# Gate values summed in 2, 4, 4, 4 and 2 contraction chunks, and the order of work at the end of an attention head

**Trace summary.** The page is one execution under the profiler, slowest core; times in us unless marked ns, Lnnn a source line. Parts: engine busy times, 40 slices in busy tenths (PEclk is TensorE's granted clock), DMA queues, the critical chain, the costliest instruction groups (busy, mean ns, idle before and its releaser), DMA issues.

```text
span 1714.4 us, 23907 instructions; the slowest of 8 cores (1692.2 to 1714.4 us)
## 1 busy us (share of the span) xinstructions
PE 1665.1 (97%) x8648; PEld 795.8 (46%) x8648; DVE 627.5 (37%) x1186; ACT 395.3 (23%) x684; POOL 115.0 (7%) x221
## 2 busy tenths in 40 slices
PE   6999999999999989999999999999999999999997
PEld 2444555555555444444444444444444444444443
DVE  1772121211112345555455534431131221311586
ACT  2200100001001545565455522401101111011000
POOL 3100000000000000000000010011010010100000
PEclk9999999999999999999999999999999999999999
DMA  9987155444463965577645462446556464441831
GB/s 137 175 167 139 58 99 99 89 90 89 89 118 66 212 99 134 126 152 161 147 106 119 98 110 44 80 69 110 92 90 115 80 123 80 72 83 37 260 145 74
DMA packets 80721, 190.07 MB, mean 111 GB/s; under 512 B 12704, under 2 KB 42016, under 8 KB 74720
## 3 DMA queue, kind: packets, MB, share of 16 engines
q0 software_dynamic: 31248, 110.18, 39.3%
q1 hardware_dynamic: 49360, 78.36, 15.5%
HBM read 273.09 MB, written 25.59 MB: 174 GB/s over the span
## 4 chain that ended last, share of the span: by engine, by line
PE 90%; DMA 6%; DVE 2%; issue 1%; POOL 0%; DVEq 0%; ACT 0%; SPq 0%; ACTq 0%; POOLq 0%
PE ps L564 34%; PE ps L604 10%; PE ps L762 10%; PE ps L619 10%; PE ps L772 6%; PE ps L659 3%; PE ps L644 3%; PE ps L548 3%; PE ps L540 3%; DMA R_P<-sel_scr 2%; PE ps L612 2%; PE ps L530 2%; PE ps L522 2%; DMA R_P<-rec_scr 1%; PE ps L680 1%; DMA rec_scr<-rq 1%
## 5 line engine op out<-in xcount | busy, mean ns | idle before, releaser
L564 PE MATMUL ps<-R_XT,R_P 128*128 128x512 bf16 x3072 | 707.2, 381 | 3.0 <-DVE R_P L1108 3.0
L564 PEld LDWEIGHTS ps<-R_XT,R_P 128*128 128x128 bf16 x3072 | 298.9, 98 | 347.5 <-issue 9.3
L879 ACT ACTIVATE R_P<-ps 128x512 bf16<-128x512 f32 (+2 forms) x320 | 163.1, 556 | 58.9 <-PE ps L644 53.7
L762 PE MATMUL ps<-R_Y,R_P 128*128 128x512 bf16 x768 | 168.4, 379 | 0.0
L619 PE MATMUL ps<-R_MG,R_P 128*128 128x512 bf16 x768 | 168.1, 379 | 0.0
L604 PE MATMUL ps<-R_P,R_Y 128*128 128x384 bf16 x1024 | 167.7, 326 | 0.0
L914 ACT ACTIVATE R_P<-ps 128x512 f32<-128x512 f32 x96 | 57.3, 597 | 418.4 <-PE ps L564 418.4
L1145 DVE TENSOR_TENSOR R_P<-R_P 128x512 bf16<-128x512 bf16 (+2 forms) x336 | 117.4, 371 | 62.1 <-ACT R_P L879 44.5
L1244 DVE TENSOR_TENSOR rden<-ps,R_P 128x512 f32<-128x512 f32 x32 | 22.1, 692 | 320.4 <-PE ps L762 320.1
L604 PEld LDWEIGHTS ps<-R_P,R_Y 128*128 128x128 bf16 x1024 | 100.2, 98 | 67.1
L659 PE MATMUL ps<-R_P,R_MG 128*128 128x512 bf16 (+3 forms) x432 | 116.4, 313 | 11.6 <-DVE R_P L1145 8.1
(11 more groups left out here) (122 smaller groups left out, 1092.2 us busy)
## 6 DMA issues: line engine op xcount, KB each, us to landing
R_P<-wA POOLq DMA_DIRECT2D x96, 512.0 KB, 6.1
R_P<-xc POOLq DMA_DIRECT2D x8, 1536.0 KB, 14.4
R_P<-wbr POOLq DMA_DIRECT2D x48, 256.0 KB, 4.9
R_MG<-kT_scr SPq DMA_DIRECT2D x8, 1024.0 KB, 14.3
R_MG<-v_scr SPq DMA_DIRECT2D x8, 1024.0 KB, 16.3
kT_scr<-R_P SPq DMA_DIRECT2D x8, 768.0 KB, 3.8
v_scr<-R_P SPq DMA_DIRECT2D x16, 384.0 KB, 3.1
R_Y<-wA POOLq DMA_DIRECT2D x8, 512.0 KB, 17.7
```

The lines of the kernel that those rows point to most:

```text
L564: i = h.matmul(PS[bank_of[name]][:, :], lhsT=ws[sl][:, kc, :], rhs=xT[:, kc, half * 512:(half + 1) * 512], start=kc == 0, stop=kc == 15)
L762: i = h.matmul(PS[b][:, :], lhsT=wbr_sb[fc % 2][br][:, kc, :], rhs=Y[:, br * 8 + kc, half * 512:(half + 1) * 512], start=kc == 0, stop=kc ...
L879: h.activation(out=pT[k % 8][:, 0:w], in_=PS[banks.of("s", hd, ui)][:, 0:w], func=AF.Exp, scale=SCALE_A).then_inc(act_exp.handle, act_exp. ...
```

**Starting point.**

| what | value |
|---|---|
| time, median of 3 runs | 1717.13 us (1716.58 to 1719.83) |
| the profiled execution's own time | 1715.98 us |
| span of that execution, slowest core (3) | 1714.4 us |
| spans of cores 0 to 7 | 1692.2, 1711.1, 1696.6, 1714.4, 1712.5, 1693.0, 1709.1, 1692.2 us |
| mean granted TensorE clock, cores 0 and 3 | 0.996 and 0.991 of full speed |
| TensorE matmul (PE) busy | 1665.1 us, 97% of the span |
| VectorE (DVE), ScalarE (ACT), GpSimd (POOL) busy | 627.5, 395.3, 115.0 us |
| share of the chain of waits that is TensorE, DMA, VectorE | 90%, 6%, 2% |

**Reference program.**

```python
proj = x @ w_in
q_a, k_a, v_a, z_a, u_g, v_g, z_g, q_c, z_c, g_logit = split(proj)
# A: causal attention over the own block of 256 keys and the 3 past blocks
#    with the highest q . mean(k_block), 8 heads of 128
y_a = _moba_attention(q_a, k_a, v_a) * silu(z_a)
# B: u * (w_causal @ layer_norm(gelu(v)) + b_s), 8 groups of 128 channels
y_g = _spatial_gating(u_g, v_g, w_s, b_s, ln_v_g, ln_v_b) * silu(z_g)
# C: attention to 256 memory tokens, 4 heads of 256
y_c = _memory_attention(q_c, mem_k, mem_v) * silu(z_c)
gates = sigmoid(g_logit)
merged = gates[0] * (y_a @ w_branch_attn) + gates[1] * (y_g @ w_branch_sgu) + gates[2] * (y_c @ w_branch_mem)
x = layer_norm(2 ** 0.25 * x + merged @ w_out)
```

**Change tried.** The gate values are summed in groups of 2, 4, 4, 4 and 2 chunks. In attention: the next head's block scores are computed at unit 27 of a head and its blocks chosen at units 30, 33 and 36; finish of a head's second half moves to unit 10 of the next head, and finish of the first half ahead of invert_sums of the second; u and mix come ahead of z; keys and values of the next head are loaded after the first half's sums and not at the end of the head before; three of the eight mask loads are issued ahead of the second half's reciprocals.

```diff
--- before.py
+++ after.py
@@ -270,7 +270,7 @@
             W += [("q", 0, wA[0])] * (c == 7) + [("mk", c, wmk[c]), ("mv", c, wmv[c])]
         W += [("z", 0, wA[24]), ("zg", 0, wA[48]), ("u", 0, wA[32])]
         for h in range(1, 8):
-            W += [("q", h, wA[h]), ("zg", h, wA[48 + h]), ("z", h, wA[24 + h]), ("u", h, wA[32 + h])]
+            W += [("q", h, wA[h]), ("zg", h, wA[48 + h]), ("u", h, wA[32 + h]), ("z", h, wA[24 + h])]
         for c in range(4):
             W += [("qc", 2 * c + i, wA[56 + 2 * c + i]) for i in range(2)] + [("zc", 2 * c + i, wA[64 + 2 * c + i]) for i in range(2)]
         for fc in range(16):
@@ -282,6 +282,8 @@
             slot_of[n, c], before_of[n, c], last_of[sl] = sl, last_of.get(sl), (n, c)
 
         KV_ON_ACT = lambda t, half: (t + half) % 2 == 0
+
+        VG_PARTS = [(0,), (1, 2), (3, 4), (5, 6), (7,)]
 
         PIECES = [[slice(w * j, w * j + w) for j in range(2048 // w)] for w in [1024] * 7 + [512]]
         O_ORDER = [(tt, q) for tt in range(2) for q in range(3)] + [(0, 3), (1, 3)] + [(tt, q) for tt in range(2, 8) for q in range(4)]
@@ -307,7 +309,7 @@
                     e.wait_ge(l_vg[1][7])
                 h.dma_start(out=wk_sb[hd], in_=wA[8 + hd]).then_inc(l_wk[hd].handle, l_wk[hd].up(by=16))
             for half in range(2):
-                e.wait_ge(pe_proj, "vg", 3, 7, half)
+                e.wait_ge(pe_proj, "vg", 4, 7, half)
                 for j in range(2):
                     ks = slice(8 * j, 8 * j + 8)
                     s = l_va[half][j]
@@ -334,7 +336,7 @@
                     stream(("mk", g - 1), ("mv", g - 1))
             stream(("q", 0), ("mk", 7), ("mv", 7), ("z", 0), ("zg", 0), ("u", 0))
             for hd in range(1, 8):
-                stream(("q", hd), ("zg", hd), ("z", hd), ("u", hd))
+                stream(("q", hd), ("zg", hd), ("u", hd), ("z", hd))
 
             def load_wbr(fc):
                 for br in range(3):
@@ -438,8 +440,6 @@
             load_vh(0)
             for g in range(3, 8):
                 load_mask(0, g)
-            load_kt(1)
-            load_vh(1)
 
             def turn_sums(hd, half):
 
@@ -459,19 +459,23 @@
                     l_rec[half].handle, l_rec[half].up(hd, by=16))
 
             for hd in range(8):
+                nxt = hd + 1
                 turn_sums(hd, 0)
+                if nxt < 8:
+                    if hd >= 1:
+                        e.wait_ge(pe_att, "pv", hd - 1, NU // 4 - 1)
+                    load_kt(nxt)
+                    load_vh(nxt)
                 hand_round(hd, 0)
                 turn_sums(hd, 1)
-                if hd + 1 < 8:
-                    store_sel(h, e, hd + 1)
+                if nxt < 8:
+                    store_sel(h, e, nxt)
+                    for g in range(3):
+                        load_mask(nxt, g)
                 hand_round(hd, 1)
-                if hd + 1 < 8:
-                    for g in range(8):
-                        load_mask(hd + 1, g)
-                e.wait_ge(pe_att, "pv", hd, NU // 4 - 1)
-                if hd + 2 < 8:
-                    load_kt(hd + 2)
-                    load_vh(hd + 2)
+                if nxt < 8:
+                    for g in range(3, 8):
+                        load_mask(nxt, g)
 
             e.wait_ge(pe_proj, "g2", 15, 1)
             for tt in range(6):
@@ -505,30 +509,31 @@
 
 
 
-            def vg_bank(four, tt, half):
-                who = (act_vg, tt, half) if four == 0 else (dve_vg, four, tt, half)
-                return banks.take(e, ALL8, ("vg", four, tt, half), who)
-
-            for four in range(4):
-                for i in (2 * four, 2 * four + 1):
+            def vg_bank(part, tt, half):
+                who = (act_vg, tt, half) if part == 0 else (dve_vg, part, tt, half)
+                return banks.take(e, ALL8, ("vg", part, tt, half), who)
+
+            for part, pairs in enumerate(VG_PARTS):
+                k0, k1 = 2 * pairs[0], 2 * pairs[-1] + 1
+                for i in pairs:
                     for ks in ([(0,), (1,)] if i == 0 else [(2 * i, 2 * i + 1)]):
                         n = ks[0] if i == 0 else i + 1
                         e.wait_ge(l_xo[n])
                         e.wait_ge(l_vg[0][n])
                         for tt in range(8):
-                            if ks[0] == 4 * four:
-                                vg_bank(four, tt, 0)
+                            if ks[0] == k0:
+                                vg_bank(part, tt, 0)
                             for kc in ks:
-                                m = h.matmul(PS[tt][:, :], lhsT=xT[:, kc, tt * 128:(tt + 1) * 128], rhs=wB[:, 0, kc, :], start=kc == 4 * four, stop=kc == 4 * four + 3)
-                            if ks[-1] == 4 * four + 3:
-                                m.then_inc(pe_proj.handle, pe_proj.up("vg", four, tt, 0))
-                for i in (2 * four, 2 * four + 1):
+                                m = h.matmul(PS[tt][:, :], lhsT=xT[:, kc, tt * 128:(tt + 1) * 128], rhs=wB[:, 0, kc, :], start=kc == k0, stop=kc == k1)
+                            if ks[-1] == k1:
+                                m.then_inc(pe_proj.handle, pe_proj.up("vg", part, tt, 0))
+                for i in pairs:
                     e.wait_ge(l_vg[1][i])
                 for tt in range(8):
-                    vg_bank(four, tt, 1)
-                    for kc in range(4 * four, 4 * four + 4):
-                        m = h.matmul(PS[tt][:, :], lhsT=xT[:, kc, tt * 128:(tt + 1) * 128], rhs=wB[:, 1, kc, :], start=kc == 4 * four, stop=kc == 4 * four + 3)
-                    m.then_inc(pe_proj.handle, pe_proj.up("vg", four, tt, 1))
+                    vg_bank(part, tt, 1)
+                    for kc in range(k0, k1 + 1):
+                        m = h.matmul(PS[tt][:, :], lhsT=xT[:, kc, tt * 128:(tt + 1) * 128], rhs=wB[:, 1, kc, :], start=kc == k0, stop=kc == k1)
+                    m.then_inc(pe_proj.handle, pe_proj.up("vg", part, tt, 1))
 
 
             for hd in range(8):
@@ -691,21 +696,21 @@
                         proj((3,), *early, 0, range(4 * ui, 4 * ui + 4))
                     elif 6 <= ui < 22:
                         proj((3,), *early, 1, range(ui - 6, ui - 5))
+                    elif ui == 27 and nxt < 8:
+                        block_scores((3,), nxt)
                     if ui >= LAG:
                         pv(hd, ui - LAG)
                 for n in range(LAG):
                     proj(SCORES, *late, 0, range(4 * n, 4 * n + 4))
                     pv(hd, NU - LAG + n)
-                if nxt < 8:
-                    block_scores(SCORES, nxt)
                 proj(SCORES, *late, 1)
                 if nxt < 8:
+                    transpose_sel(SCORES, nxt)
+                    proj(SCORES, "u", nxt, 0)
+                    mix(SCORES, nxt)
+                    proj(SCORES, "u", nxt, 1)
                     proj(SCORES, "z", nxt, 0)
-                    transpose_sel(SCORES, nxt)
                     proj(SCORES, "z", nxt, 1)
-                    proj(SCORES, "u", nxt, 0)
-                    proj(SCORES, "u", nxt, 1)
-                    mix(SCORES, nxt)
 
 
             def score_c(hc, half, mt):
@@ -793,7 +798,7 @@
             for half in range(2):
                 for tt in range(8):
                     v = gv[:, tt, half * 512:(half + 1) * 512]
-                    e.wait_ge(dve_vg, 3, tt, half)
+                    e.wait_ge(dve_vg, 4, tt, half)
                     h.activation(out=v, in_=v, func=AF.Gelu_apprx_tanh).then_inc(act_proj.handle, act_proj.up("vg", tt, half))
             for hd in range(8):
                 if hd >= 4:
@@ -886,10 +891,10 @@
                     break
                 e.wait_ge(dve_mix, hd, 1, "y")
                 gated("zg", nxt, szg, AF.Silu)
+                gated("u", nxt, gu, AF.Gelu_apprx_tanh)
                 if hd >= 1:
                     e.wait_ge(dve_fin, hd - 1, 1, "y")
                 gated("z", nxt, sz[nxt % 2], AF.Silu)
-                gated("u", nxt, gu, AF.Gelu_apprx_tanh)
 
             def zc_in(c):
                 hc = c // 2
@@ -953,16 +958,16 @@
         def dve_program(h):
             e = Engine(h)
             h.memset(onesb[:], 1.0).then_inc(dve_c.handle, dve_c.up("ones"))
-            for four in range(1, 4):
+            for part in range(1, 5):
                 for half in range(2):
                     for tt in range(8):
                         v = gv[:, tt, half * 512:(half + 1) * 512]
-                        e.wait_ge(pe_proj, "vg", four, tt, half)
-                        if four == 1:
+                        e.wait_ge(pe_proj, "vg", part, tt, half)
+                        if part == 1:
                             e.wait_ge(act_vg, tt, half)
                         else:
-                            e.wait_ge(dve_vg, four - 1, tt, half)
-                        h.tensor_tensor(out=v, in0=PS[banks.of("vg", four, tt, half)][:, :], in1=v, op=ALU.add).then_inc(dve_vg.handle, dve_vg.up(four, tt, half))
```

(30 more changed lines are left out.)

**Outcome.** Change in run time: -1.2%.

The changed kernel took 1698.38 us against 1718.11 us before (medians of runs in turn on one chip); the ratio is 0.9879, with a 95% interval of 0.9862 to 0.9896. In some executions the cores of a die show a lower granted clock and take longer: the median of 1698.38 us takes in one of them (2032.98 us), the three others took 1696.15 to 1699.82 us, and all ratios and intervals go by undisturbed executions alone.

What follows compares the result with a forecast made beforehand. TensorE, busy for 97% of the span, was taken as the bound, so only waits and lost clock could be won: 3 (start) + 13 (head waits) + 7 (clock) = 23 us; predicted 1693 us, range 1684 to 1706.

Steps and rivals of the forecast that it cites:

- 3 us at the start: Start, gate-value sums: 16 matmuls of chunks 0 and 1 run inside TensorE's second wait; gain about 3 us.
- 13 us of waits in the heads: Heads: waits of 17 us, less 2 for added VectorE work and a remainder of 2, give about 13 us.
- 7 us of clock: Heads: mean granted clock 0.98 lost about 9 us of 460; with fewer waits 7 come back.
- The diagonal-mask wait: Heads: TensorE's 3.3 us of waits for the diagonal mask were expected to stay.
- the early choice of blocks: Heads: choosing blocks ahead of the head's end, one of three moves expected to remove mixed and mask waits.
- not about 2: Heads: a remainder of 2 us of waits was expected to stay, subtracted in reaching about 13 us.
- a wait of 4.1 us: Start: TensorE's second wait, for chunks 2 and 3, to be filled by 16 matmuls of about 3.5 us.
- nearly keep pace: Start: with 16 matmuls run inside the second wait, the loads then nearly keep pace; gain about 3 us.
- The way it could have been slower: Heads: VectorE's selection and finish among masks hold TensorE up 5 us in each of seven heads; 1725 us; slower 0.06.
- the 2 us: Heads: work added to VectorE inside the loop costs TensorE about 2 us.
- the gain of the mixed wait: Between heads: nearly all of the 9.0 us that TensorE waits behind mixed's first addition was expected to go.
- that of the mask waits: Heads: most of TensorE's 8.1 us of waits for masks was expected to go.

**Why the prediction was nearly right, and what it misread.**

The prediction was 1693 us, a gain of about 24 us, and 1698.38 us were measured, a gain of 19.7 us (ratio 0.9879, 0.9862 to 0.9896). Its sum was 3 us at the start, 13 us of waits in the heads and 7 us of clock: 23 us, which would give 1694 us. The runs showed about 0, 14.3 and 5.7 us.

**The main cause.** Between two heads the kernel before had two waits that fed on the same queue: the next score matmul waited for a PSUM bank that mixed frees, and mixed (the gating branch's work on VectorE) stood behind finish (the multiplication of the head's output by the reciprocal sums), which waited for reciprocals on their way through DRAM; and the masks of the next head were loaded behind those reciprocals, with 2 MB of keys and values landing among them. The change moves finish away from mixed and the large loads away from the masks, and it takes both. With finish moved alone the kernel took 1715.44 us (ratio 1.0, 0.9982 to 1.0018): mixed was free, and the waits for masks rose from 4.8 to 11.1 us, as a mean of the 8 cores. With the loads moved alone it took 1777.47 us, since the reciprocals' 2 KB store then took 9 to 12 us on the slowest core behind three mask loads and the scores waited 75.9 us for mixed. With both it took 1700.2 us (0.988 to 0.9917). With the whole change but all loads at their old place it took 1711.69 us (0.9965 to 0.9989), and with only keys and values there 1705.07 us (0.9904 to 0.9945). Everything else in the change is together worth 2 to 3 us, which these intervals do not tell from nothing.

**Waits between the heads: the size was right.** Predicted: about 13 us less. On the slowest core TensorE's waits in the heads went from 23.4 to 9.1 us, 14.3 less. This was made up a little differently. The diagonal-mask wait, 3.3 us, was forecast to stay and went, because z now stands between mix and the first scores: with both moves but z ahead of u as before it was 4.5 us on every core. The prediction also counted the early choice of blocks among what frees the masks. With that put back at the head's end the kernel took 1699.87 us (0.9895 to 0.993) and waited for masks for 0 to 3.4 us, though 11.3 us of other waits in that kernel may have given the masks time. Nothing in the runs shows that the early choice gains anything. Of the mask waits 5.2 us stayed, not about 2; 3.5 of them are one wait at the first boundary that the chain shows, where the reciprocals' store took 13.87 us and the last five masks are issued behind it:

```profile
616.42 13.87 DMA rec_scr<-rq
630.35 0.34 SPq L458
630.77 9.87 DMA R_P<-sel_scr
```

This is the price of the new order, paid where it can still be seen.

**The clock: right in kind, 5.7 us and not 7.** Predicted: 7 us back. The heads' stretch on the slowest core shrank by 20.0 us, 14.3 of it waits. The other 5.7 us is busy time: the same 2306 matmuls kept TensorE busy for 379.7 us before, at a mean granted clock of 0.97, and for 374.0 us after, at 0.99. In the kernel before one sees a wait and then the clock (start:end, length, busy us of TensorE, weight loads, VectorE, ScalarE, GpSimd, then granted clock, DMA share, GB/s):

```profile
630.00:640.00 10.00, 7.45 (x47) 3.34 (x47) 4.08 (x11) 6.01 (x12) 0.00 (x0) 1.00 1.03 178
640.00:650.00 10.00, 8.09 (x43) 3.62 (x44) 5.53 (x15) 4.75 (x8) 0.00 (x0) 0.83 0.92 192
```

One wait of 3.85 us for a mask, which VectorE multiplies in and whose load VectorE had itself awaited for 5.50 us, lies across the two. The clock of the second stretch was 0.83 on average, a mix of full (2.4 GHz) and half (1.2 GHz), as single matmuls show:

```profile
637.68 0.38 PE L564 MATMUL ps<-R_XT,R_P 128*128 128x512 bf16 x1
641.91 0.48 PE L659 MATMUL ps<-R_P,R_MG 128*128 128x256 bf16 x2 [3.85 <-DVE R_P L1145]
642.61 0.63 PE L564 MATMUL ps<-R_XT,R_P 128*128 128x512 bf16 x1
645.49 0.38 PE L564 MATMUL ps<-R_XT,R_P 128*128 128x512 bf16 x1
```

The Trainium skill (TensorE: Matmul & The Clock Gate, section "HAM oscillation — how this bites in real kernels") describes waits for DMA that drop the clock to half, so that the work after each runs slow; the trace agrees, with 0.63 us for a matmul of 512 columns after the wait and 0.38 us before it and from 645.3 us on.

**The start: the step that failed.** Predicted: 3 us from sums in groups of 2, 4, 4, 4 and 2 chunks, since 16 matmuls of chunks 0 and 1 would fill a wait of 4.1 us and the loads would then nearly keep pace. They filled it, and the stage ended where it had: at 72.6 us before and 72.5 us after, as a mean of the 8 cores. In the four profiled kernels with the old groups these means are 72.6, 72.9, 72.9 and 72.3 us, in the four with the new ones 72.5, 72.2, 72.2 and 72.3: 0.4 us between their averages. What failed is "nearly keep pace". In the new order the first matmuls of chunks 4 and 5 come after 48 matmuls and not after 64. Their weights were there in time before, when they began at 31.3 us on core 3. Now six of the 8 cores waited 2.3 to 3.4 us for them, until 24.8 to 27.0 us, and what followed ran at the lower clock at first. All waits of the stage behind the first came to 4.6 us before and 4.3 us after, as a mean of the 8 cores: the wait was moved, not filled. The prediction took no row for the arrival of these weights.

**The way it could have been slower did not come.** VectorE, busy with selection and finish among the masks, was feared to hold up TensorE by 5 us in each head, and forecast to cost 2 us. On the three cores with the shortest mask waits (1, 3 and 7) these come to 1.7 us in 8 times, 0.3 us at most, so the 2 us was well sized. With the choice of blocks back at the head's end two cores had none.

**What the prediction took for granted.** It added the gain of the mixed wait and that of the mask waits as if each belonged to its own part of the change. The sum came out only because both parts are there, and no step of the prediction says that they need each other; that much is luck. For either part alone such a sum would have been wrong: finish moved alone gained nothing, and the loads moved alone lost 3.5%.

**What to carry to other kernels.**

Two waits at one boundary that are served by one queue are one problem: moving either off the path can turn it into the other, so change the consumer (take the work that waits out of the way) before reordering the queue, and price them together. A small transfer on which work stands must not be issued behind large ones, unless that work has been moved out of the way first, as here. Work that is pulled forward into a wait for loads brings all later work forward too: look up when the next loads arrive before counting the gain.

**What the runs showed of the hardware.**

The reciprocals' store of 2 KB landed in a median of 1.8 us in the kernel before. In the changed kernel, on the slowest core, the broadcast that waits for it followed 7.7 to 13.9 us after it where three mask loads (1344 KB) were issued just ahead, and 1.4 to 3.3 us after it elsewhere.

The spans show a pattern in pairs of cores (0 and 1, 2 and 3, 4 and 5, 6 and 7). In each of the 20 undisturbed executions of the kernel before whose spans are on record, one core of every pair took 1689.1 to 1702.6 us and the other 1706.6 to 1718.1 us, 13.7 to 20.9 us more; which of the two it was changed from one execution to the next. So the loss was not one of a core's place, and it always fell on one of two neighbours. With the changed kernel the two differed by 3.3 to 6.8 us in its four undisturbed executions. What neighbours share that makes one of them late was not found.
